# The order of a mixture-of-experts stage's items: five large ones, then the small ones

## What was changed

The two loops over pairs (one large, one small) and the loop over the remaining large items become one loop over five large items on each of TensorE, ScalarE and VectorE; the loop over the remaining small items starts at item 5. The table that gives each slot its expert, the test that tells small items (it selects what a slot's next load waits for), and the count of small items follow. The order becomes five large, then four small with these inputs; the work in each item is the same. ScalarE's loops change as TensorE's do and are left out here.

```diff
--- before.py
+++ after.py
@@ -35,8 +35,7 @@
 N_HEAVY, N_LIGHT = 5, 3
 SPARE = 4
 N_ITEMS = N_EXPERTS + SPARE
-PAIRS = 2
-SLOT_PLACE = (0, 5, 1, 6, 2, 3, 4, 7)
+SLOT_PLACE = tuple(range(N_EXPERTS))
 HEAD = 64
 SCALE2 = HEAD ** -0.5
 N_HEADS2 = 16
@@ -152,7 +151,7 @@
 
 def light_item(t):
 
-    return t >= PAIRS + N_HEAVY or (t < 2 * PAIRS and t % 2 == 1)
+    return t >= N_HEAVY
 
 
 def light_rows(h):
@@ -740,9 +739,9 @@
             sp.wait_ge(s_items_ready, 2)
             for t in range(1, N_EXPERTS):
                 expert(sp.value_load(item_list[0:1, t:t + 1], min_val=0, max_val=N_EXPERTS - 1), t)
-            n_light = sp.value_load(item_list[0:1, N_ITEMS:N_ITEMS + 1], min_val=1, max_val=1 + SPARE)
+            n_light = sp.value_load(item_list[0:1, N_ITEMS:N_ITEMS + 1], min_val=N_LIGHT, max_val=N_LIGHT + SPARE)
             for t in range(N_EXPERTS, N_ITEMS):
-                with sp.If(n_light > t - N_EXPERTS + 1):
+                with sp.If(n_light > t - N_HEAVY):
                     expert(sp.value_load(item_list[0:1, t:t + 1], min_val=0, max_val=N_EXPERTS - 1), t)
 
 
@@ -1203,17 +1202,14 @@
             pe.wait_ge(s_items_ready, 1)
             pe.wait_ge(s_htok_sb, 4)
             gather(0)
-            with pe.Fori(0, PAIRS) as i:
-                expert(2 * i)
-                expert(2 * i + 1, i)
-            with pe.Fori(2 * PAIRS, PAIRS + N_HEAVY) as it:
+            with pe.Fori(0, N_HEAVY) as it:
                 expert(it)
             pe.wait_ge(s_items_ready, 2)
-            n_light = pe.value_load(item_list[0:1, N_ITEMS:N_ITEMS + 1], min_val=1, max_val=1 + SPARE)
+            n_light = pe.value_load(item_list[0:1, N_ITEMS:N_ITEMS + 1], min_val=N_LIGHT, max_val=N_LIGHT + SPARE)
             with pe.Fori(0, n_light) as i:
-                expert(i + PAIRS + N_HEAVY, i + PAIRS)
-            pe.wait_ge(s_ye_sb, 2 * (n_light + PAIRS + N_HEAVY) + 2)
-            pe.wait_ge(s_put_sb, n_light + PAIRS + N_HEAVY)
+                expert(i + N_HEAVY, i)
+            pe.wait_ge(s_ye_sb, 2 * (n_light + N_HEAVY) + 2)
+            pe.wait_ge(s_put_sb, n_light + N_HEAVY)
             for b in range(4):
                 for j in range(2):
                     i = 2 * b + j
...
@@ -2288,7 +2281,7 @@
             dve.tensor_tensor(chosen12[:, 8:12, :], spare16[:, :, 0:8], spare16[:, :, 8:16], ALU.add)
             by_slot(off4, spare16, off16.unsqueeze(1).broadcast_to([P, SPARE, 16]), spare16b)
             by_slot(ids_f[:, 0:N_ITEMS], chosen12, iota8_row.unsqueeze(1).broadcast_to([P, N_ITEMS, 8]), own12[:, 0:N_ITEMS, :])
-            dve.tensor_scalar(ids_f[:, N_ITEMS:N_ITEMS + 1], place16[:, 15:16], 1.0, None, ALU.add)
+            dve.tensor_scalar(ids_f[:, N_ITEMS:N_ITEMS + 1], place16[:, 15:16], float(N_LIGHT), None, ALU.add)
             dve.drain()
             dve.tensor_copy(item_list[:, :], ids_f).then_inc(s_items_ready, 1)
             wide12 = own12.rearrange("p (t n) e -> p t n e", t=2)
...
```

More of the change, by code:

```diff
@@ L1713, in _ @@
             act.wait_ge(s_down_zero, 1)
[L1714 to L1717, removed]
+            with act.Fori(0, N_HEAVY) as it:
                 expert(it)
             act.wait_ge(s_items_ready, 2)
-            n_light = act.value_load(item_list[0:1, N_ITEMS:N_ITEMS + 1], min_val=1, max_val=1 + SPARE)
+            n_light = act.value_load(item_list[0:1, N_ITEMS:N_ITEMS + 1], min_val=N_LIGHT, max_val=N_LIGHT + SPARE)
             with act.Fori(0, n_light) as i:
-                expert(i + PAIRS + N_HEAVY, i + PAIRS)
-            act.wait_ge(s_quarter_used, QUARTERS * (n_light + PAIRS + N_HEAVY) + SPLIT)
+                expert(i + N_HEAVY, i)
+            act.wait_ge(s_quarter_used, QUARTERS * (n_light + N_HEAVY) + SPLIT)
             act.activation(ye[:, 0:512], bank(6), ACT.Copy).then_inc(s_ye_sb, 1)
@@ L2366, in _ @@
             dve.wait_ge(s_down_zero, 1)
[L2367 to L2370, removed]
+            with dve.Fori(0, N_HEAVY) as it:
                 expert(it)
             dve.wait_ge(s_items_ready, 2)
-            n_light = dve.value_load(item_list[0:1, N_ITEMS:N_ITEMS + 1], min_val=1, max_val=1 + SPARE)
+            n_light = dve.value_load(item_list[0:1, N_ITEMS:N_ITEMS + 1], min_val=N_LIGHT, max_val=N_LIGHT + SPARE)
             with dve.Fori(0, n_light) as i:
-                expert(i + PAIRS + N_HEAVY, i + PAIRS)
+                expert(i + N_HEAVY, i)
             def add_expert(i, y):
@@ L2382, in _ @@
                 add_expert(i, y_T[:, i, :])
-            dve.wait_ge(s_quarter_used, QUARTERS * (n_light + PAIRS + N_HEAVY) + SPLIT)
+            dve.wait_ge(s_quarter_used, QUARTERS * (n_light + N_HEAVY) + SPLIT)
             dve.tensor_copy(ye[:, 512:1024], bank(7)).then_inc(s_ye_sb, 1)
@@ L2388, in _ @@
             for b in range(4):
-                dve.wait_ge(s_y_ready, 4 * (n_light + PAIRS + N_HEAVY) + b + 1)
+                dve.wait_ge(s_y_ready, 4 * (n_light + N_HEAVY) + b + 1)
                 for i in range(2):
```

## The computation

```python
def _moe(h, router, w1, w3, w2):
    b, t, d = h.shape
    hf = h.reshape(b * t, d)
    logits = (hf @ router).astype(jnp.float32)
    top_v, top_i = lax.top_k(logits, TOP_K)
    top_w = jax.nn.softmax(top_v, axis=-1)
    gates = jnp.sum(jax.nn.one_hot(top_i, N_EXPERTS, dtype=jnp.float32) * top_w[..., None], axis=-2).astype(h.dtype)
    y = jnp.zeros_like(hf)
    for e in range(N_EXPERTS):
        y = y + gates[:, e:e + 1] * _swiglu(hf, w1[e], w3[e], w2[e])
    return y.reshape(b, t, d)
```

## Baseline

| | before |
|---|---|
| median of 3 runs | 2493.18 us (2490.92 to 2493.83) |
| the profiled execution, its time | 2495.62 us |
| its span | 2493.9 us |
| TensorE busy (PE) | 2314.3 us, 93% |
| VectorE busy (DVE) | 1315.5 us, 53% |
| ScalarE busy (ACT) | 969.9 us, 39% |
| L1176, small items going up: PE, x896 | 235.7 us, 38.9 us idle before it for DMA |
| L1190, small items going down: PE, x448 | 105.8 us, 10.9 us idle before it for DMA |
| splitting by L2334 (DVE), x420 | 505.0 us |
| weights of the experts | 189 DMAs of 2048 KB |

### Its profile

How to read it: one execution, slowest core, us unless ns; L and a number is a source line. 1 busy time by engine, 2 the same in 40 slices (tenths; PEclk the granted TensorE clock), 3 DMA queues, 4 the chain that set the end, 5 groups by cost and what they waited for, 6 DMA issues and landing times.

```text
span 2493.9 us, 30125 instructions
## 1 busy us (share of the span) xinstructions
PE 2314.3 (93%) x11294; PEld 1687.3 (68%) x11294; DVE 1315.5 (53%) x1999; ACT 969.9 (39%) x1410; POOL 56.9 (2%) x93
## 2 busy tenths in 40 slices
PE   5999899999799899889988999999888899999997
PEld 3557688888346787348635888886333487778997
DVE  4896533345323696039613989896011357724554
ACT  4124322244213485038403878784000124412443
POOL 0000000000130000000000000000000300000000
PEclk8999999999999799999999999999999999999999
DMA  9883332222120398989899989898999532233541
GB/s 376 326 348 102 101 95 84 91 101 90 46 101 16 120 361 324 393 340 372 332 374 364 374 325 372 324 372 331 377 399 381 216 113 88 91 125 139 197 172 51
DMA packets 167897, 580.06 MB, mean 233 GB/s; under 512 B 4720, under 2 KB 29424, under 8 KB 145008
## 3 DMA queue, kind: packets, MB, share of 16 engines
q1 hardware_dynamic: 167648, 578.11, 61.8%
q0 software_dynamic: 144, 0.52, 0.1%
HBM read 577.57 MB, written 1.05 MB: 232 GB/s over the span
## 4 chain that ended last, share of the span: by engine, by line
PE 78%; DMA 8%; DVE 8%; DVEq 2%; issue 2%; ACT 1%; SPq 0%; ACTq 0%
PE psum L802 16%; PE psum L803 15%; PE psum L804 15%; PE psum L795 14%; DMA ring<-in_o_exp_w 8%; PE psum L1176 6%; PE psum L1190 3%; DVE region L2003 1%; PE psum L818 1%; DVEq L2006 1%; PE psum L1143 1%; DVE region_r L2334 1%; PE psum L1133 1%; DVE rstd L1861 1%; PE psum L1048 1%
## 5 line engine op out<-in xcount | busy, mean ns | idle before, releaser
L802 PE MATMUL psum<-region_r 128*128 128x512 f32 (+1 forms) x2072 | 770.3, 372 | 42.0 <-DVE region_r L2334 16.0
L803 PE MATMUL psum<-region_r 128*128 128x512 f32 (+1 forms) x1976 | 720.8, 365 | 0.0
L804 PE MATMUL psum<-region_r 128*128 128x512 f32 (+1 forms) x1976 | 720.2, 364 | 0.0
L2334 DVE TENSOR_TENSOR region_r<-ring,region_r 128x1024 fp32r<-128x1024 f32 x420 | 505.0, 1223 | 97.8 <-ACT region_r L1682 78.1
L1682 ACT ACTIVATE region_r<-ring 128x1024 fp32r<-128x1024 f32 x420 | 443.4, 1062 | 173.0 <-PE psum L804 145.5
L802 PEld LDWEIGHTS psum<-region_r 128*128 128x128 f32 x2072 | 395.7, 191 | 124.0 <-issue 31.9
L804 PEld LDWEIGHTS psum<-region_r 128*128 128x128 f32 x1976 | 376.6, 191 | 59.8
L803 PEld LDWEIGHTS psum<-region_r 128*128 128x128 f32 x1976 | 377.4, 191 | 56.1
L1176 PE MATMUL psum<-ring,region 128*64 128x512 f32 x896 | 235.7, 600 | 38.9 <-DMA ring<-in_o_exp_w 38.9
L1176 PEld LDWEIGHTS psum<-ring,region 128*64 128x64 f32 x896 | 66.2, 136 | 182.1 <-issue 106.9
L795 PE MATMUL psum<-H,ring 128*128 128x256 f32 (+1 forms) x656 | 156.2, 396 | 6.1 <-ACT H L1469 6.1
(11 more groups left out here) (350 smaller groups left out, 2046.3 us busy)
## 6 DMA issues: line engine op xcount, KB each, us to landing
ring<-in_o_exp_w SPq DMA_DIRECT2D x189, 2048.0 KB, 9.0
ring<-in_w_ada SPq DMA_DIRECT2D x24, 2048.0 KB, 10.9
ring<-in_w_ff SPq DMA_DIRECT2D x16, 2048.0 KB, 8.0
ring<-in_e_ffn_w SPq DMA_DIRECT2D x22, 1024.0 KB, 7.8
ring<-in_w_in SPq DMA_DIRECT2D x10, 2048.0 KB, 8.0
region<-in_e_w_in SPq DMA_DIRECT2D x4, 2048.0 KB, 15.7
ring<-in_e_ffn_w SPq DMA_DIRECT2D x4, 2048.0 KB, 7.7
ring<-in_e_w_out SPq DMA_DIRECT2D x2, 2048.0 KB, 9.3
```

Source lines behind the costliest of these rows:

```text
L802: pe.matmul(out, a_hi, b_hi, start=first, stop=False)
L803: pe.matmul(out, a_hi, b_lo, start=False, stop=False)
L804: mm = pe.matmul(out, a_lo, b_hi, start=False, stop=last)
L2334: dve.tensor_tensor(w_lo[:, q % SPLIT, :], ring[:, expert_slot(j), r * QUARTER:(r + 1) * QUARTER], w_hi[:, q % SPLIT, :].bitcast(F32), ALU ...
```

## Timing with the edit

Change in run time: -0.22%.

Five large items first and the small ones in a row took 2489.06 us (median of 20 runs, 2482.12 to 2493.82) against 2494.86 us (20 runs, 2488.41 to 2501.25): a ratio of 0.9978, interval 0.9968 to 0.9987, 5.8 us less. Two later sessions with 7 runs each of the changed kernel gave 0.9962 (0.9947 to 0.9977) and 0.9965 (0.9951 to 0.9979); their medians are 6.7 and 6.8 us less, and the ratios read as times would be 9.5 and 8.7 us less. The change is faster. By the session with 20 runs of each kernel it brings about half of the 12.3 us forecast, and its interval ends at 8.0 us; the wider intervals of the two later sessions end at 13.2 and 12.2 us.

The account below looks back on a forecast made before the run. TensorE was taken to bound large items, the weight stream small ones. Two large-large and two small-small intervals (479.04 us) replace two turns (491.37 us): 2493.18 - 12.3 gives 2480.9 us, range 2475 to 2488 us.

Parts of the forecast that it names:

- a turn from a large item to a small one and back: Mixture-of-experts stage: two turns go, so intervals of 246.15 + 245.22 = 491.37 us become 479.04 us, 12.3 us less.
- each large item behind a large one takes 126.17 us: Interval from gather to gather, large after large: TensorE is busy for 126.01 of 126.17 us and bounds it; two more come.
- the interval from the last large item to the first small one takes 117.17 us: First small item after a large one: 117.17 us before, more than the 113.35 us of the one behind it.
- a small item behind a small one takes 113.35 us: Small after small: TensorE busy for 99.70 us, DMA share 0.99, 388 GB/s, weight stream bounds it; two more such intervals come.
- the lead of loaded chunks from a large item buys little: Chunks loaded ahead that a large item hands to a small one; that small item still took 117.17 against 113.35 us.
- The strongest way to slower: Four small items in a row at only 358 GB/s: 122.9 us each, 28.6 us added, 2509.5 us; slower had chance 0.05.

## Looking back

### Why the prediction had the way right and the size wrong

Forecast were 12.3 us less, 2480.9 us with a range of 2475 to 2488 us; measured were 5.8 us less, 2489.06 us, just outside the range. The stage runs five large and four small items; intervals are counted from one item's gather to the next one's, and a turn is a change from a large item to a small one and back.

The main cause, outright: a row of four small items is longer than the prediction had it, which eats most of what the second turn that goes should bring. Its three small intervals took 346.67, 345.95 and 345.09 us in three traces, 345.9 us in the mean, where the prediction charged three times 113.35 = 340.05 us. With one of the two turns taken away alone the kernel took 0.9967 and 0.9957 of the time before, with both 0.9978, 0.9962 and 0.9965; side by side on one chip it was 2484.29 us with one away and 2485.70 us with both, so the second turn brought nothing that can be measured.

- What a turn from a large item to a small one and back costs against keeping alike together (6.2 us): right within what the runs can tell. With one turn more than before, and two table loads more with it, the kernel took 1.0025 of the time (1.0013 to 1.0037), 3.2 to 9.2 us. With one away its median was 7.9 and 8.2 us lower. The rows themselves vary, though: the two turns took 491.37 us in the trace that the prediction read and 488.60 us in a second trace of the same kernel, and with the rows of that trace the forecast would have been 9.8 us. So part of the 12.3 us was the chance of one trace.
- That each large item behind a large one takes 126.17 us: nearly. It took 126.36 to 126.67 us with one exception of 128.06 us, which adds 1.0, 3.0 and 1.2 us over the four. (In the exception TensorE waited 1.4 us once for a split; why, no run shows.) Two table loads of 1.28 us stand in each large item of the one loop, ten in all, where the kernel before had four. With Silu's table loaded ahead of the loop they were gone and the intervals 126.17 to 126.22 us. So the table loads cost about 1 us of the shortfall. The prediction had no term for them.
- That the interval from the last large item to the first small one takes 117.17 us: 117.55 and 117.67 us in two traces, 119.91 us in the third, where TensorE's granted clock was 0.96. 1.2 us in the mean.
- That a small item behind a small one takes 113.35 us, "the weight stream bounds it": this is the step that failed. The term was 113.35 us for each and measured 115.3 us in the mean. It was one interval, read as a steady rate. It was no lucky sample: a second trace of the kernel before has 113.24 us. But it stood in a row of two, and the price doesn't carry over to a row of four. A small interval isn't bound by the stream alone, although the DMA share reads 0.99: chunks land every 5.1 us (410 GB/s) while loads are queued, at which the 44.04 MB would take 107.4 us (an estimate from these two figures). Twice in an interval, in the last block with its transposes and in the scatter, TensorE frees no slot for so long that the loads on their way run down to one, and the next is issued late. With half of the matmul columns left out in the small items (one run) the interval fell to 110.2 to 112.7 us, with the same 44 MB. So what delays TensorE or the load behind the scatter is not hidden, it adds up: that load's issue and its duration give each of 18 small intervals within 0.4 us. It took 7.5 to 7.9 us in shorter rows and 7.5 to 9.9 us in rows of four, as one of its 16 parts landed up to 2.6 us behind the middle one. TensorE then waits up to 3.6 us for a chunk, and its clock falls behind such waits. A fall that hit the scatter cost some 2 us in one interval; the other three of about 117 us were as long without that.
- That the lead of loaded chunks from a large item buys little: not tested by itself.
- The strongest way to slower, a stream at only 358 GB/s in the row and 122.9 us for each interval: didn't come. The row ran at 376 to 389 GB/s, and the kernel was faster. It was the right place to look, with a size of 5.9 us in place of 28.6.

The shares, against the trace that the prediction read: 5.9 us in the small intervals, 1.7 us in the large ones, 1.2 us in the turn, 8.8 us of the 12.3. By the medians the shortfall is 5.5 to 6.5 us. The two don't meet exactly: a trace is one execution, and the two traces of before were 2.9 us apart in this stretch (974.24 and 971.38 us), 2.8 of them in the two turns.

Open stays why one part of a load lags, and more so in the row of four. In three traces of the changed kernel the last of the 16 parts lands 1.9 to 2.9 us behind the middle one in each of the first six loads issued in the first small interval; in the kernel before, 0.8 to 0.9 us in the small interval of its row of two. For the last two intervals of the row it isn't the experts' data: the same items were faster in the shorter row, 227.0 and 227.2 us for both against 228.0 to 229.6 us. Loads of instructions (16 KB) share the DMA engines. One starts 4.5 to 4.9 us ahead of that first interval, but ahead of another of 113.83 us too, and none stands near one of 117.42 us. So an instruction load is neither enough for the lag nor needed for it.

### What to carry to other kernels

An interval that looks bound by a stream at a DMA share of 0.99 has to be priced by what ends its waits, and its GB/s compared with what the queue reaches while it is full (388 against 410 here): where the queue runs down, a load's latency and every delay of the consumer count in full, and one sample in a short row is no steady rate. Price each repetition of a change apart; here the first turn was worth 8 us and the second nothing that could be measured. And when loops are regrouped, count ScalarE's table loads: a loop that is entered with another table than it leaves pays them in each pass, and one activation ahead of it takes them out.

### What the runs showed of the hardware

- A table load takes 1283 ns and stands where the loop's entry leaves the wrong table. Two in a large item bound by TensorE cost 0.2 to 0.5 us. At the head of a large item that follows a small one, where TensorE waits for the first split, the interval took 127.89 to 130.62 us with them (four cases) and 125.57 to 128.54 us without (five cases), and TensorE's wait for the split was 5.2 to 7.2 us with them and 3.7 to 5.3 us without. The Trainium skill ("ScalarE activation tables: per-element evaluation and per-set limits", Table sets in the compiler and the runtime) says that the back end places the loads per block; the trace, with two loads in each pass of the loop, agrees. The same page (What a function is on this engine) gives 1283 ns for a load, and the trace has 1283 ns.
- A chunk is usable when the last of its 16 parts has landed (TensorE's wait ended with it, 49.1 us after the gather), and one part can be 2.5 us behind the other 15. The Trainium skill ("DMA: Bandwidth & Descriptors", Why a DMA increments its semaphore by 16 and not by 1) says that the engines of one DMA finish independently and only the full 16 means that the data are there; the traces agree.
- The stream delivers a chunk of 2 MB every 5.1 us (410 GB/s) while loads are queued, and 7.5 us after issue at best where the queue has run down to one other load.
- TensorE's clock fell to half within 1.2 us of the end of a wait of 2.0 to 3.6 us, 12 times in 18 small intervals. The one that hit the scatter made it 5.41 us in place of 3.72.
